# Three gate tiles of the second layer computed beside the state-space mixer instead of beside the stick-breaking attention

**Profile.** How to read it: one execution, slowest core, us unless ns; L and a number is a source line. 1 busy time by engine, 2 the same in 40 slices (tenths; PEclk the granted TensorE clock), 3 DMA queues, 4 the chain that set the end, 5 groups by cost and what they waited for, 6 DMA issues and landing times.

```text
span 3608.1 us, 48657 instructions
## 1 busy us (share of the span) xinstructions
PE 2956.7 (82%) x20526; PEld 1607.9 (45%) x20526; DVE 1678.9 (47%) x2806; ACT 1118.4 (31%) x1901; POOL 919.1 (25%) x860
## 2 busy tenths in 40 slices
PE   6748797888777885997979988785987899994998
PEld 2335364564333441443645445442433466661443
DVE  5762232315899973213077554432434445442211
ACT  3110322336221224313278531113223222223421
POOL 2100220011010103621277424441421111012550
PEclk8866898898889896998999998887998999996999
DMA  3230310020011115421100110112111110005422
GB/s 111 98 49 17 121 48 24 24 68 12 33 56 47 59 71 209 146 94 70 48 18 24 60 41 33 35 36 102 53 58 59 48 38 31 32 23 195 172 100 76
DMA packets 112507, 237.91 MB, mean 66 GB/s; under 512 B 15456, under 2 KB 24288, under 8 KB 112288
## 3 DMA queue, kind: packets, MB, share of 16 engines
q1 hardware_dynamic: 91552, 197.04, 16.9%
q10 hardware_dynamic: 20736, 37.76, 2.8%
HBM read 166.46 MB, written 67.11 MB: 65 GB/s over the span
## 4 chain that ended last, share of the span: by engine, by line
PE 56%; DVE 28%; ACT 7%; DMA 4%; issue 2%; POOL 2%; SPq 1%; DVEq 0%; ACTq 0%; POOLq 0%
PE bank L539 36%; DVE arena L1837 5%; DVE arena L1835 5%; DVE arena L1198 4%; PE bank L542 3%; PE bank L977 2%; DVE arena L1011 1%; DVE arena L1823 1%; PE bank L2485 1%; PE bank L2130 1%; PE bank L2478 1%; PE bank L1432 1%; DVE arena L2002 1%; PE bank L1103 1%; DVE arena L2010 1%
## 5 line engine op out<-in xcount | busy, mean ns | idle before, releaser
L539 PE MATMUL bank<-arena 128*128 128x512 bf16 (+1 forms) x8208 | 1892.6, 389 | 186.1 <-POOL arena L2988 77.1
L539 PEld LDWEIGHTS bank<-arena 128*128 128x128 bf16 (+1 forms) x8208 | 799.1, 99 | 1228.8 <-issue 207.2
L782 POOL TENSOR_TENSOR arena<-arena 128x512 bf16<-128x512 f32 (+1 forms) x364 | 442.5, 1239 | 1449.1 <-ACT arena L564 1449.0
L582 ACT ACTIVATE arena<-bank 128x512 f32<-128x512 f32 x144 | 85.5, 593 | 598.5 <-PE bank L539 597.3
L564 ACT ACTIVATE arena<-arena 128x512 bf16<-128x512 f32 (+1 forms) x364 | 204.6, 614 | 41.7 <-PE bank L539 21.3
L1835 DVE MAX8 arena<-arena 128x8 f32<-128x384 f32 (+5 forms) x192 | 171.6, 894 | 5.6
L1837 DVE MATCH_REPLACE8 arena<-arena 128x384 f32<-128x384 f32 (+5 forms) x192 | 168.4, 877 | 0.0
L760 DVE TENSOR_TENSOR arena<-bank,arena 128x512 f32<-128x512 f32 x96 | 65.2, 691 | 188.5 <-PE bank L539 148.5
L1198 DVE TENSOR_TENSOR arena<-arena 128x16 f32<-128x16 f32 (+8 forms) x385 | 130.4, 339 | 34.3 <-DMA arena<-in_ssm_b 21.0
L2002 DVE TENSOR_SCALAR arena<-arena 128x512 f32<-128x512 f32 x72 | 54.9, 791 | 184.3 <-ACT arena L1967 184.1
L542 PE MATMUL bank<-arena 128*128 128x256 bf16 (+1 forms) x1152 | 123.9, 270 | 0.0
(11 more groups left out here) (350 smaller groups left out, 3690.5 us busy)
## 6 DMA issues: line engine op xcount, KB each, us to landing
arena<-in_dense SPq DMA_DIRECT2D x356, 256.0 KB, 2.9
arena<-gates_second SPq DMA_DIRECT2D x40, 512.0 KB, 4.6
gates_first<-arena ACTq DMA_DIRECT2D x72, 256.0 KB, 2.0
arena<-gates_first SPq DMA_DIRECT2D x36, 512.0 KB, 5.2
gates_second<-arena ACTq DMA_DIRECT2D x72, 256.0 KB, 2.0
arena<-in_xT SPq DMA_DIRECT2D x16, 512.0 KB, 4.5
arena<-y_second SPq DMA_DIRECT2D x16, 512.0 KB, 4.7
y_first<-arena SPq DMA_DIRECT2D x3, 2048.0 KB, 7.2
```

What stands on the lines that cost most here:

```text
L539: op = e.matmul(out, w[:, a, own, u.m0:u.m0 + u.mw], src[:, b, kk, half_cols(u.n)], start=kk + n == 0, stop=kk == u.kt - 1 and n == 2)
L582: e.activation(k.gate_out[:, slot, :], ps, ACT.Copy).then_inc(*done)
L782: e.tensor_tensor(w[:, 1, ks, :], k.staged(t, half), w[:, 0, ks, :], ALU.subtract).then_inc(*k.up("weight_low", i, half))
```

**Timings so far.**

| what | value |
|---|---|
| time, median of 3 runs | 3614.28 us |
| the profiled execution's own time | 3609.38 us |
| its span | 3608.1 us |
| TensorE matmuls busy | 2956.7 us, 82% |
| VectorE busy | 1678.9 us, 47% |
| ScalarE busy | 1118.4 us, 31% |
| GpSimd busy | 919.1 us, 25% |
| granted TensorE clock, mean | 0.895 |

**Computes.**

```python
def hybrid_layer_2(x, norm_g, w_in, ...):
    h = rms_norm(x, norm_g)
    proj = h @ w_in
    sb_cols, ssd_cols, rw_cols, gate_cols = _split(proj, [SB_COLS, SSD_COLS, RW_COLS, GATE_COLS])
    q, k, v, sb_gate = _split(sb_cols, [SB_WIDTH] * 4)
    y_sb = stick_breaking_attention(q.reshape(shp), k.reshape(shp), v.reshape(shp)) * jax.nn.silu(sb_gate)
    z, xbc, dt_raw = _split(ssd_cols, [SSD_WIDTH, SSD_CONV_CH, SSD_HEADS])
    y_ssd = ssd_mixer(xbc, dt_raw, conv_w, conv_b, dt_bias, a_log, d_skip)
    y_ssd = rms_norm(y_ssd * jax.nn.silu(z), ssd_norm_g)
    y_rw, rw_gate = rwkv7_mixer(rw_cols, ...)
    y_rw = y_rw * jax.nn.silu(rw_gate)
    g_sb, g_ssd, g_rw = _split(jax.nn.sigmoid(gate_cols), [D_MODEL] * N_BRANCH)
    merged = g_sb * (y_sb @ w_out_sb) + g_ssd * (y_ssd @ w_out_ssd) + g_rw * (y_rw @ w_out_rw)
    return x + merged @ w_o
```

**Modification.** The second layer's list of gate tiles is cut at another place: two tiles instead of five stand ahead of the state-space columns, and twelve instead of nine behind them. The number of dense steps that the stages ask for is changed to match: 16 instead of 40 in the stick-breaking rounds, 96 instead of 72 in the state-space rounds.

```diff
@@ class Plan, order @@
-        self.gate_tiles(2, "w_in_2", gates[0:5], (5,))
+        self.gate_tiles(2, "w_in_2", gates[0:2], (5,))
         for i in range(10):
             self.channel_tile("sx", "h2", "w_in_2", X0 + P * i, i)
         self.channel_tile("sdt", "h2", "w_in_2", X0 + 1280, 0, ncol=DH)
-        self.gate_tiles(2, "w_in_2", gates[5:14], (5,))
+        self.gate_tiles(2, "w_in_2", gates[2:14], (5,))
...
-STICK_STEPS = [40 * (i + 1) // len(STICK_ROUNDS) - 40 * i // len(STICK_ROUNDS) for i in range(len(STICK_ROUNDS))]
+STICK_STEPS = [16 * (i + 1) // len(STICK_ROUNDS) - 16 * i // len(STICK_ROUNDS) for i in range(len(STICK_ROUNDS))]
...
-SSD_STEPS = [72 * (i + 1) // len(SSD_ROUNDS) - 72 * i // len(SSD_ROUNDS) for i in range(len(SSD_ROUNDS))]
+SSD_STEPS = [96 * (i + 1) // len(SSD_ROUNDS) - 96 * i // len(SSD_ROUNDS) for i in range(len(SSD_ROUNDS))]
```

**Predicted.** A loop through ScalarE, VectorE and GpSimd was taken to bound the stick rounds, TensorE the state-space rounds apart from one wait per chunk: 3614 - 12 + 30 = 3632 us, 8 times in 10 between 3608 and 3648 us.

**Effect.** The kernel now needs 0.67% more time.

The kernel takes 3636.29 us (median of 4 runs, 3634.88 to 3638.67) beside 3613.60 us for the kernel before: the ratio is 1.0067, with a 95% interval of 1.0049 to 1.0084. The change makes the kernel 0.67% slower, 22.7 us by the medians.

A forecast was written before the change was run, and what follows sets the result against it.

The forecast's parts named there:

- one term too large: Stick stage: losing the gate tiles' ScalarE copies and splits, half the GpSimd splits and a little TensorE takes 12 us off.
- the 33 us that 144 matmuls take at 229 ns each: State-space stage: the moved matmuls lie on TensorE's path; twelve take 2.75 us at full clock, so 144 take 33 us.
- the loss: State-space stage: 33 us of moved matmuls, less perhaps 3 us taken up by small waits, adds 30 us.
- the gain: Stick stage: with the three gate tiles moved out, 12 us come off.
- The 3 us that I took off for small waits: State-space stage: small waits outside the chunk-end wait take up perhaps 3 us of the moved matmuls.
- The wait at a chunk's end: State-space stage: TensorE waits about 6.6 us per chunk for VectorE to free a bank; dense steps behind can't fill it.
- The other side: Gate matmuls set the stick rounds, 33 us leave; 15 us vanish in state-space waits and clock: 3599 us; faster 0.18.

**Why the prediction was right, with one term too large.**

The prediction was 3632 us, slower by 18; the kernel takes 3636.3 us, slower by 0.67% (0.49 to 0.84%). The main cause of the outcome is TensorE's own time beside the state-space mixer: the three tiles moved there lengthen it by 32.6 us, of which 29.3 went when as many matmuls as were moved, 144, were left out again and all else stayed. That is most of the 33 us that 144 matmuls take at 229 ns each, and the stick-breaking stage gave back only 5.9 us for losing them. Against the forecast the loss is larger and the gain smaller, so no errors cancelled to make it right.

**The added matmuls lie on the path.** The prediction said that TensorE sets the pace of the state-space rounds, apart from a wait of 6.6 us at the end of each chunk, and added 30 us. Right. The rounds grew from 250.5 to 280.4 us, and their end by 2.7. The chain of waits holds 34 us more of dense matmuls there. With the third product left out in nine of the twelve tiles, so that TensorE had as many matmuls as before the change while ScalarE's copies, GpSimd's splits and the bank handovers stayed, the rounds took 250.6 us and the kernel was level with the one before (ratio 0.9998, 0.9987 to 1.0008); with the end of the rounds 3.3 us of the cost were left. The 3 us that I took off for small waits were not there: the waits for the one gate bank grew by 2.8 us instead.

**The wait at a chunk's end can't take them up.** The prediction said that the dense steps come behind this wait in TensorE's order. Right: the seven waits are 46.3 us in all, before and after. With the dense steps of that round put ahead of the wait, the rounds became 20.4 us shorter, and the kernel's ratio fell from 1.0067 to 1.0019. Behind the wait the matmuls also run at the lower of the clock's two levels: in the kernel before, twelve took 5.20 us there, at a granted clock of 0.51, and 2.75 us further on, at 1.00. The Trainium skill (TensorE: Matmul & The Clock Gate, section "Why this matters for your kernels") warns of idle gaps between bursts of matmuls, after which the clock is back at half rate; the trace agrees, with 6.61 us of idle time ahead of the 5.20 us.

**The stick stage gives back little.** Here a term was mis-sized. The prediction added up 7.2 us of ScalarE, half of GpSimd's 7.4 us and about 1 us of TensorE, and took 12 us off. The stage became 5.9 us shorter in the trace of the kernel after, and 3.5 to 5.9 in all the traces with two tiles there. The step that failed is the summing: parts of several engines were taken off one after the other, although they run side by side in a loop. TensorE's part was nothing in the traces: with two thirds of the moved matmuls left out while the tiles still stood in the stick rounds, the rounds took 226.5 us instead of 226.6. (The whole kernel then took 5.7 us less; its trace has that outside these rounds, most of it where the kernel is the same.) Of ScalarE and GpSimd no more than one engine's part came back. Over the same stage ScalarE was busy for 168.0 us after the change, against 174.6 before, 6.6 less, and GpSimd for 162.4 against 169.5, 7.1 less; what TensorE lost in work it now mostly waits. These are its waits in the stick rounds, first before the change, then after (us in total, times, longest):

```profile
PE bank L1918 <- ACT arena L1981: 5.1, 7, 2.3
PE bank L1950 <- DVE arena L2018: 4.3, 4, 1.9
```

```profile
PE bank L1918 <- ACT arena L1981: 12.6, 7, 3.9
PE bank L1950 <- DVE arena L2018: 11.6, 15, 1.8
```

TensorE waits longer for ScalarE's exponential (L1981) and for VectorE's subtraction (L2018), both links of the loop, by 7.5 and 7.3 us. How the 5.9 us divide between ScalarE and GpSimd was not tried.

**The other side.** The strongest way to a faster kernel was that the gate matmuls set the stick rounds and that 15 us of them vanish in waits of the other stage (3599 us). Both halves fell: without two thirds of these matmuls the stick rounds were no shorter, and the waits of the other stage took up nothing (46.3 us before and after).

Not settled is what the clock would do with lighter rounds. With two of three products left out in just the three moved tiles after the change, the state-space rounds fell by only 10.2 us though 22 us of matmuls were gone, and the granted clock of the first 43 us was 0.54 instead of 0.82.

**What to carry to other kernels.**

Filler work belongs beside the stage in which its engine waits between its own instructions, and not beside the one where that engine is merely less busy by its share: here TensorE was busy for 86% of the stick rounds and 79% of the state-space rounds, yet it had slack in the first and none in the second, since the idle time of the second lay mostly in one wait per chunk (46.3 us in all) that its order put ahead of the filler. To see what a wait can take up, look at what stands behind it in that engine's order; moving filler ahead of the wait was worth 20 us after the change, which still left that kernel slower than the one before (ratio 1.0019); what the same order would give the kernel before was not tried. Gains of several engines in one loop are not added up.

**What the runs showed of the hardware.**

In one run TensorE's clock stayed at the lower of its two levels while the engine was busy almost without a break. In all these kernels TensorE is idle for 11.5 us shortly ahead of the state-space rounds and begins them at the lower level. With two thirds of the matmuls of the first tiles left out, TensorE was busy for 27.3 of the first 28 us of the state-space rounds (2161 to 2189 us), and the granted clock was 0.50; over the first 43 us it was 0.54. The rows of its timeline there show the eight decay matmuls at 2.07 us, against 1.15 at full clock, and four dense ones at 1.89, one round after the other:

```profile
2165.00 2.07 PE L2130 MATMUL bank<-arena 16*128 16x128 f32 x8
2167.01 1.89 PE L539 MATMUL bank<-arena 128*128 128x512 bf16 x4
2168.68 1.81 PE L2140 MATMUL bank<-arena 128*128 128x64 f32 x8
2170.42 2.07 PE L2130 MATMUL bank<-arena 16*128 16x128 f32 x8
```

With the full rounds of the kernel after, the clock in the first 43 us was 0.82: there the first twelve dense matmuls took 5.28 us, and the eight decay matmuls behind them already 1.15. A busy share of TensorE that is read at the lower clock therefore tells little of how much work it has.
